# A hybrid decoder layer on one core: the order of VectorE's convolutions and answers, and a first tap on ScalarE

### What is the reference?

```python
def causal_dwconv(x, buf, w, b):              # width 4, on q, k, v (3 x 1024 channels) and on C's input
    xc = jnp.concatenate([buf, x], axis=1)
    y = w[0] * xc[:, 0:L]
    for j in range(1, CONV_W):
        y = y + w[j] * xc[:, j:j + L]
    return y if b is None else y + b, xc[:, L:]

def gated_delta_chunked(q, k, v, g, beta, S0):   # 8 heads
    ...
    A = jnp.where(strict, bi * jnp.einsum('bhtd,bhsd->bhts', ki, ki) * gam, 0.0)
    sol = lax.linalg.triangular_solve(eye + A, rhs, left_side=True, lower=True, unit_diagonal=True)
    ...

proj = jnp.einsum('bld,de->ble', rmsnorm(x, g_mix_pre), w_in)       # 2048 x 8208
qkv, buf_b_new = causal_dwconv(concat(bq, bk, bv), buf_b, b_conv_w, None)
qb, kb, vb = split(silu(qkv))
# ... three head groups, output projection, then a SwiGLU feed-forward with 2048 x 5632 matrices
```

### What was edited?

In rounds 0 to 3 the three convolutions stood at places 6 and 7, 9 and 10, and 12, four taps each on VectorE. Now they stand behind the mixer's step at places 10, 11 and 12, and VectorE computes only taps 1 to 3; the first tap (a product with a scale) is ScalarE's (`first_tap`), at place 4 for the first group and right behind the SiLU of the convolution before it for the other two. SiLU moves from places 7, 11, 14 to 11, 12, 14. In rounds 1 to 4 VectorE's answer to a level's first product, at places 6 to 9, moves from behind the low half of the place to ahead of it (`b_answer`, called by `ahead`). The semaphore of the raw columns now counts three for each convolution of these rounds.

```diff
+            def first_tap(n, slot):                       # ScalarE
+                act.wait_ge(raw_q, 3 * n + 2)
+                if not isinstance(n, int) or n > 0:
+                    act.wait_ge(silu_done, 2 * n)
+                for t in range(2):
+                    last = A(conv[:, t], xraw[:, slot, t, 0:CW], scale=convw[:, slot, t, 0:1])
+                last.then_inc(raw_q, 1)
...
-                    if kind == "b" and pos in (7, 11, 14):
+                    if kind == "b" and pos == 4:
+                        first_tap(3 * r, 0)
+                    if kind == "b" and pos in (11, 12, 14):
+                        i = (11, 12, 14).index(pos)
...
-                        silu_conv(3 * r + q - 1, q - 1)
+                        silu_conv(3 * r + i, i)
+                        if i < 2:
+                            first_tap(3 * r + i + 1, (i + 1) % 2)
...
             def convolve(n, slot, base, bias=None, taps=range(CONVW)):
-                if 0 in taps:
-                    dve.wait_ge(raw_q, 2 * n + 2)
-                    after(silu_done, 2 * n)
+                if bias is None:
+                    dve.wait_ge(raw_q, 3 * n + 3)
+                else:
+                    dve.wait_ge(raw_q, 2 * n + 2 + 3 * B_ROUNDS)
+                    dve.wait_ge(silu_done, 2 * n)
...
+            def b_answer(pos, n):                         # VectorE
+                if 6 <= pos <= 9:
+                    dve.wait_ge(mx["x"], 6 * n + pos - 5)
+                    dve.transpose(YT, ps[:, 4, 0:P]).then_inc(mx["xc"], 1)
+                    tt(XM.rearrange("p r (x t) -> p r x t", x=4),
+                       wide(ps[:, 4, P:2 * P].rearrange("p (r t) -> p r t", r=4)), by_block, mul).then_inc(mx["xc"], 1)
...
                 if 6 <= pos <= 9:                         # in b_step
                     l = pos - 4
-                    dve.wait_ge(mx["x"], 6 * n + l - 1)
-                    dve.transpose(YT, ps[:, 4, 0:P]).then_inc(mx["xc"], 1)
-                    tt(XM.rearrange("p r (x t) -> p r x t", x=4),
-                       wide(ps[:, 4, P:2 * P].rearrange("p (r t) -> p r t", r=4)), by_block, mul).then_inc(mx["xc"], 1)
...
-            def round_(r, kind, mixer, fin, before=lambda pos: None):
+            def round_(r, kind, mixer, fin, before=lambda pos: None, ahead=lambda pos: None):
                 for pos in range(SLOTS):
+                    ahead(pos)
                     if not isinstance(r, int) or SLOTS * r + pos + AHEAD >= RING:
                         lo(SLOTS * r + pos + AHEAD, (pos + AHEAD) % RING)
                     q = pos // 4
                     before(pos)
-                    if kind == "b" and pos == 12:
-                        chained[0] = 2 * CV
-                        convolve(3 * r + 2, 0, 3 * CV * r)
                     mixer(pos)
...
-                    if kind == "b" and pos in (6, 7, 9, 10):
-                        if pos in (6, 9):
-                            chained[0] = CV * (q - 1)
-                        convolve(3 * r + q - 1, q - 1, 3 * CV * r,
-                                 taps=range(0, 2) if pos in (6, 9) else range(2, CONVW))
+                    if kind == "b" and pos in (10, 11, 12):
+                        i = pos - 10
+                        chained[0] = TAPS * i
+                        convolve(3 * r + i, i % 2, 3 * TAPS * r, taps=range(1, CONVW))
```

More of the change, by code:

```diff
@@ L1425, in round_ @@
                         silu_conv(12 + i, i, ACT.Copy)
-                    if kind == "b" and pos in (7, 11, 14):
+                    if kind == "b" and pos == 4:
+                        first_tap(3 * r, 0)
+                    if kind == "b" and pos in (11, 12, 14):
+                        i = (11, 12, 14).index(pos)
                         if not isinstance(r, int) or r > 0:
                             act.wait_ge(mx["nrm"], 2 * r)
-                            if pos == 14:
+                            if i == 2:
                                 act.wait_ge(mx["us"], 6 * r)
-                        silu_conv(3 * r + q - 1, q - 1)
+                        silu_conv(3 * r + i, i)
+                        if i < 2:
+                            first_tap(3 * r + i + 1, (i + 1) % 2)
                     if prev and pos == 1:
@@ L1778, in convolve @@
                         x = xraw[:, slot, t, j:j + CW]
-                        if j == 0 and bias is not None:
+                        if j == 0:
                             ins = tsc(conv[:, t], x, w, bias[:, t:t + 1], mul, add)
-                        elif j == 0:
-                            ins = tsc(conv[:, t], x, w, None, mul)
                         else:
@@ L1793, in level_mask, with wide @@
                 return tt(AL, AT[:, :, :], masks[:, l, :].unsqueeze(1).broadcast_to([P, 4, P]), mul)
+            by_block = blk[:, :].unsqueeze(1).broadcast_to([P, 4, 4]).unsqueeze(3).broadcast_to([P, 4, 4, 32])
+            def wide(a):
+                return a.unsqueeze(2).broadcast_to([P, 4, 4, 32])
+            def b_answer(pos, n):
[4 more added lines that the diff above has]
+                       wide(ps[:, 4, P:2 * P].rearrange("p (r t) -> p r t", r=4)), by_block, mul).then_inc(mx["xc"], 1)
             def b_step(pos, n):
@@ L1872, in b_step @@
                     l = pos - 4
-                    by_block = blk[:, :].unsqueeze(1).broadcast_to([P, 4, 4]).unsqueeze(3).broadcast_to([P, 4, 4, 32])
-                    wide = lambda a: a.unsqueeze(2).broadcast_to([P, 4, 4, 32])
-                    dve.wait_ge(mx["x"], 6 * n + l - 1)
-                    dve.transpose(YT, ps[:, 4, 0:P]).then_inc(mx["xc"], 1)
-                    tt(XM.rearrange("p r (x t) -> p r x t", x=4),
-                       wide(ps[:, 4, P:2 * P].rearrange("p (r t) -> p r t", r=4)), by_block, mul).then_inc(mx["xc"], 1)
                     if l < LEVELS - 2:
@@ L2044, in _ @@
             CV = 3
-            def round_(r, kind, mixer, fin, before=lambda pos: None):
+            TAPS = 2
+            def round_(r, kind, mixer, fin, before=lambda pos: None, ahead=lambda pos: None):
                 for pos in range(SLOTS):
+                    ahead(pos)
                     if not isinstance(r, int) or SLOTS * r + pos + AHEAD >= RING:
@@ L2058, in round_ @@
                         chained[0] = CV * i
-                        convolve(12 + i, i, 12 * CV, params[:, C_BIAS + 2 * i:C_BIAS + 2 * i + 2])
-                    if kind == "b" and pos in (6, 7, 9, 10):
-                        if pos in (6, 9):
-                            chained[0] = CV * (q - 1)
-                        convolve(3 * r + q - 1, q - 1, 3 * CV * r,
-                                 taps=range(0, 2) if pos in (6, 9) else range(2, CONVW))
+                        convolve(12 + i, i, 3 * B_ROUNDS * TAPS, params[:, C_BIAS + 2 * i:C_BIAS + 2 * i + 2])
+                    if kind == "b" and pos in (10, 11, 12):
+                        i = pos - 10
+                        chained[0] = TAPS * i
+                        convolve(3 * r + i, i % 2, 3 * TAPS * r, taps=range(1, CONVW))
                     if pos == 15 and fin is not None:
@@ L2093, in _ @@
             dve.wait_ge(st_dve, 34)
-            round_(1, "b", lambda pos: b_step(pos, 0), (0, 4, B_NORM))
+            round_(1, "b", lambda pos: b_step(pos, 0), (0, 4, B_NORM), ahead=lambda pos: b_answer(pos, 0))
             with dve.Fori(2, B_ROUNDS) as r:
-                round_(r, "b", lambda pos: b_step(pos, r - 1), (r - 1, 2 * r + 2, B_NORM))
-            round_(4, "a", lambda pos: b_step(pos, 3), (3, 10, B_NORM))
+                round_(r, "b", lambda pos: b_step(pos, r - 1), (r - 1, 2 * r + 2, B_NORM),
+                       ahead=lambda pos: b_answer(pos, r - 1))
+            round_(4, "a", lambda pos: b_step(pos, 3), (3, 10, B_NORM), ahead=lambda pos: b_answer(pos, 3))
             round_(5, "a", lambda pos: a_step(pos, 4, 0), (4, 0, A_NORM))
```

### Where does the old version spend its time?

One profiled execution on the slowest core, in us unless ns is written; L12 is line 12 of the kernel. 1 busy time (PEld: TensorE's weight loads), 2 busy tenths in 40 slices (PEclk: granted clock), 3 DMA queues, 4 the chain that ended last, 5 costly groups with the idle time before them and its releaser, 6 DMA issues.

```text
span 1387.3 us, 28222 instructions
## 1 busy us (share of the span) xinstructions
PE 1360.2 (98%) x11459; PEld 1322.4 (95%) x11459; DVE 843.9 (61%) x1210; ACT 678.7 (49%) x948; POOL 72.2 (5%) x154
## 2 busy tenths in 40 slices
PE   9998989899999999999999999999999999999998
PEld 6997979798999999999999999999999999999998
DVE  5678777878597976476555555555555544444443
ACT  6454646556575685465444444444444434443333
POOL 4010201010201010200000000000000000000000
PEclk9999999999999999999999999999999999999999
DMA  6463635455466446645655555555655555555552
GB/s 211 134 180 95 198 111 152 135 150 165 150 183 194 145 148 205 187 133 160 206 179 182 177 181 179 181 180 181 181 181 181 181 180 180 179 180 180 182 182 79
DMA packets 225255, 234.10 MB, mean 169 GB/s; under 512 B 10443, under 2 KB 220526, under 8 KB 224900
## 3 DMA queue, kind: packets, MB, share of 16 engines
q1 hardware_dynamic: 220500, 218.86, 51.1%
q0 software_dynamic: 4672, 14.04, 3.5%
HBM read 223.45 MB, written 9.65 MB: 168 GB/s over the span
## 4 chain that ended last, share of the span: by engine, by line
PE 87%; DVE 7%; ACT 3%; issue 2%; DMA 1%; SPq 0%; ACTq 0%; POOL 0%; DVEq 0%
PE ps L641 26%; PE ps L642 26%; PE ps L643 26%; DVE w_lo L1638 2%; DVE conv L1784 1%; ACT w_hi L1180 1%; PE ps L941 1%; PE ps L760 1%; DMA xtok<-in_x_prompt_dram 1%; PE ps L770 1%; PE ps L1129 1%; PE ps L667 0%; DVE rs L1877 0%; PE ps L796 0%; PE ps L849 0%
## 5 line engine op out<-in xcount | busy, mean ns | idle before, releaser
L1638 DVE TENSOR_TENSOR w_lo<-raw,w_hi 128x1024 fp32r<-128x1024 f32 x408 | 499.7, 1227 | 434.8 <-ACT w_hi L1180 433.0
L1180 ACT ACTIVATE w_hi<-raw 128x1024 fp32r<-128x1024 f32 x408 | 431.0, 1059 | 554.5 <-PE ps L643 549.0
L641 PE MATMUL ps<-act_hi,w_hi 128*128 128x264 f32 x2296 | 665.6, 290 | 0.7 <-DVE act_lo L1652 0.4
L642 PE MATMUL ps<-act_lo,w_hi 128*128 128x264 f32 x2296 | 652.4, 284 | 0.0
L643 PE MATMUL ps<-act_hi,w_lo 128*128 128x264 f32 x2296 | 651.5, 284 | 0.0
L641 PEld LDWEIGHTS ps<-act_hi,w_hi 128*128 128x128 f32 x2296 | 433.1, 189 | 8.7 <-issue 6.1
L642 PEld LDWEIGHTS ps<-act_lo,w_hi 128*128 128x128 f32 x2296 | 433.6, 189 | 1.2
L643 PEld LDWEIGHTS ps<-act_hi,w_lo 128*128 128x128 f32 x2296 | 432.3, 188 | 0.0
L642 PE MATMUL ps<-hid_lo,w_hi 128*128 128x264 f32 x696 | 197.8, 284 | 0.0
L641 PE MATMUL ps<-hid_hi,w_hi 128*128 128x264 f32 x696 | 197.7, 284 | 0.0
L643 PE MATMUL ps<-hid_hi,w_lo 128*128 128x264 f32 x696 | 197.6, 284 | 0.0
(11 more groups left out here) (386 smaller groups left out, 1064.6 us busy)
## 6 DMA issues: line engine op xcount, KB each, us to landing
raw<-in_w_in_dram SPq DMA_DIRECT2D x112, 512.0 KB, 3.7
raw<-in_w_gate_dram SPq DMA_DIRECT2D x88, 512.0 KB, 3.5
raw<-in_w_up_dram SPq DMA_DIRECT2D x88, 512.0 KB, 3.5
raw<-in_w_down_dram SPq DMA_DIRECT2D x88, 512.0 KB, 4.4
raw<-in_w_out_dram SPq DMA_DIRECT2D x32, 512.0 KB, 3.5
out_dram<-Ss POOLq DMA_DIRECT2D x12, 512.0 KB, 5.2
Ss<-in_state_gdn_dram POOLq DMA_DIRECT2D x8, 512.0 KB, 6.6
xtok<-in_x_prompt_dram SPq DMA_DIRECT2D x2, 1024.0 KB, 6.0
```

The costliest lines, as they stand in the source:

```text
L641: pe.matmul(out, wh, x_hi[:, kk], start=(kk == begin), stop=False)
L642: pe.matmul(out, wh, x_lo[:, kk], start=False, stop=False)
L1180: return act.activation(out, in_, f, **kw)
L1638: tt(w_lo[:, slot], raw[:, slot], w_hi[:, slot].bitcast(F32), sub).then_inc(lo_done, 1)
```

### How fast was the old version?

| what | value |
|---|---|
| time, median of 3 | 1389.5 us (1389.03 to 1390.3) |
| profiled execution: its time, its span | 1389.01 us, 1387.3 us |
| TensorE busy (matmul) | 1360.2 us, 98% of the span |
| VectorE, ScalarE busy | 843.9 us (61%), 678.7 us (49%) |
| chain that ended last | PE 87%, DVE 7%, ACT 3% |
| granted clock over the span | 0.997 |

### Faster or slower?

The edit saved 1.2% of the run time.

The changed kernel takes 1372.74 us (median of 4, 1372.63 to 1374.23) against 1389.35 us: 16.6 us less, a ratio of 0.9884 with a 95% interval of 0.987 to 0.9897. The forecast was 1378 us, between 1373.5 and 1383.5 us.

A forecast was written before the change was run, and what follows sets the result against it. TensorE was taken to set the time nearly everywhere, so only its idle time could come back: 13.2 us of wait plus 3.4 us of clock, 16.6 us, less 5 us of allowances, gave 11.6 us: 1378 us, between 1373.5 and 1383.5 us.

The forecast's parts named there:

- one wait: A level's second product on TensorE waits for VectorE's spread copy: 13.2 us in all, ten times, up to 2.9 us.
- 9.7 us: Rounds 1 to 3, against round 4 without convolutions: the convolutions alone are worth 3 x 3.2 = 9.7 us.
- The clock: TensorE's granted clock in rounds 1 and 2, 0.98 and 0.97: another 3.4 us if long stands made it fall.
- 5 us of allowances: Subtracted from 16.6 us: 2 us for fuller places and ScalarE's taps, 1.5 us for round 0, 1.5 us for late answers.
- the most to be had: Upper limit of the gain in the whole kernel: 13.2 us of wait plus 3.4 us of clock, 16.6 us.
- places 10 to 12: VectorE about 3 us a round fuller, using up 3.11 us idle at place 13; shares 2 us with ScalarE's taps.
- 1.5 us for round 0: Allowance for round 0, where the tables come later: a loss of 1.5 us.
- answers still late: Allowance for VectorE's answers that would still come late: a loss of 1.5 us.
- ScalarE's taps ahead of its copies: Taps stand ahead of copies for the last products; with level 7's second answer, 0.6 us a round, 2 us in all.
- The route to the other side: ScalarE waits at places 11 and 12, TensorE stands over 5 us a round, clock falls: 1394 us; slower had 0.03.

### Why the prediction named the right cause and still fell 5 us short

**The main cause: stands of TensorE for VectorE's answers within a level.** The prediction said that TensorE's idle time in the mixing rounds was nearly all one wait, of the second product of a level for VectorE's spread copy, and that both halves of the change take it away. In the profiled executions that wait went from 13.2 us to nothing, and TensorE's idle time from 4.5 to 0.5 us in each of the three rounds that have both a mixer and convolutions. The whole kernel went from 1389.35 to 1372.74 us. With only the answers ahead it took 1380.57 us, with only the convolutions behind the levels 1376.05 us. The convolutions' place is thus the larger part, as the prediction had it from round 4, which has no convolutions: it read 9.7 us there, and with that part alone the idle time of the three rounds fell by 9.7 us; the rest of its 13.1 us is the clock, 2.9 us, and round 0.

**The clock: 2.9 us where 3.4 us was counted, and its cause not shown.** The prediction added 3.4 us, if the clock fell because of the stands. These windows of the kernel before, behind the long stand of rounds 1, 2 and 3, show the granted clock (third from the end of a line):

```profile
128.00:132.00 4.00, 4.00 (x36) 3.60 (x33) 2.77 (x6) 1.16 (x4) 0.00 (x0) 0.67 0.45 131
202.00:206.00 4.00, 4.00 (x30) 3.31 (x31) 2.71 (x7) 1.33 (x5) 0.00 (x0) 0.57 0.53 142
276.00:280.00 4.00, 4.00 (x48) 3.52 (x41) 3.33 (x7) 1.52 (x5) 0.00 (x0) 1.00 0.55 143
```

After stands of 2.93 and 2.87 us it fell for a few us to its lower level, 1.2 GHz of 2.4; in round 3, after one of 2.86 us, it did not. The first view shows the two stands that were not shown before (rounds 1 and 3), the others matmuls of round 2 and of round 3:

```profile
127.37 0.66 PE L849 MATMUL ps<-rs,sq 128*32 128x128 f32 x8 [2.93 <-DVE rs L1877]
...
275.73 0.43 PE L849 MATMUL ps<-rs,sq 128*32 128x128 f32 x8 [2.86 <-DVE rs L1877]
```

```profile
202.81 0.42 PE L643 MATMUL ps<-act_hi,w_lo 128*128 128x264 f32 x1
203.03 0.42 PE L641 MATMUL ps<-act_hi,w_hi 128*128 128x264 f32 x1
```

```profile
276.43 0.28 PE L643 MATMUL ps<-act_hi,w_lo 128*128 128x264 f32 x1
276.55 0.28 PE L641 MATMUL ps<-act_hi,w_hi 128*128 128x264 f32 x1
```

Matmuls start 0.22 us apart at the lower level and 0.12 us at the full one. The Trainium skill, "TensorE: Matmul & The Clock Gate", Part 1, has a state of 1.2 GHz for an idle engine and one of 2.4 GHz for a busy one; the trace agrees, with 0.22 us between matmuls right behind a stand in round 2 and 0.12 us in round 3. What the falls cost is the excess of busy time in rounds 1 and 2 over round 3: (69.67 - 68.24) + (69.73 - 68.24) = 2.9 us. That the stands caused them is not shown by a kernel with the stands and a steady clock; it rests on the two falls right behind the longest stands and on none in these rounds where stands were at most 1.6 us. Against a rule by length speak the long stand without a fall and two shorter stands with one: 1.70 us in round 0 of the kernel with the first tap computed three times at place 10 (granted clock 0.57 from 84 to 88 us), and 1.51 us near the start of the changed kernel's profiled execution (0.57 from 12 to 16 us).

**The step that failed: 5 us of allowances that were not charged.** The prediction took the most to be had, 16.6 us, and subtracted 2 us for places 10 to 12, 1.5 us for round 0 and 1.5 us for answers still late. Measured, each is nothing or a gain:

- Places 10 to 12. VectorE was charged with about 3 us more a round, to be met by 3.11 us of idle time at place 13. That idle time was indeed used up: VectorE's wait behind it, 9.2 us in the three rounds before, is not among its waits after. But TensorE did not stand for it. The term was sized from the wrong place: the deadline is the last answer of level 7, at place 11. In the changed kernel, around that answer, in round 2:

```profile
204.28 2.91 DVE L1798 SCALAR_TENSOR_TENSOR conv<-xraw,convw,conv 128x288 f32<-128x288 f32 x6
...
207.10 1.22 DVE L1652 TENSOR_TENSOR w_lo<-raw,w_hi 128x1024 fp32r<-128x1024 f32 x1
...
208.24 0.40 DVE L1916 TENSOR_TENSOR TT<-TT,ps 64x256 f32<-64x256 f32 x1
...
208.98 0.60 PE L871 MATMUL ps<-vb,TT 128*128 128x128 f32 x4
```

The answer ends at 208.64 us and TensorE's weight load for line 871 begins at 208.86 us: in time by 0.2 us. With all four taps on VectorE the stand there was 0.26 us, and with 1.37 us more work at place 10 it was 1.61 us. So the danger that was priced exists, but its threshold lies beyond the changed kernel, by 0.2 us as read here and by 0.4 us as read from the stand that 0.64 us more work brought (0.64 - 0.26), and ScalarE's first tap, 0.6 us less for VectorE at that place, is what keeps the kernel on the good side.

- ScalarE's taps ahead of its copies cost nothing: TensorE has no wait for ScalarE among those of the changed kernel from 0 to 470 us, and with the taps back on VectorE it was slower, 1376.46 us. By the Trainium skill, "ScalarE: Activation LUTs", Rules for kernel authors, a plain multiply belongs on VectorE, which is up to about three times as fast per element in bf16. For these float32 taps the traces agree on the faster engine, 0.36 us for a first tap on VectorE against 0.53 us on ScalarE, but here VectorE's time was what TensorE waited for and ScalarE had idle time, so the slower engine was the better place.

- Round 0 did not lose 1.5 us but gained 0.8 us. The prediction had the tables (of the gates' decay) come later; they came sooner, and TensorE's wait for them in the kernel before vanished:

```profile
PE ps L985 <- DVE gz L1684: 1.2, 1, 1.2
```

Ahead of the tables VectorE now has one convolution and not two, and begins the last of their writes 29.3 us after its copy of the gate columns, where it was 32.0 us. That is the order of the convolutions and not the taps: with all four taps on VectorE it was 29.9 us. But in that kernel round 0 did lose, 52.87 us against 51.81 us before, since TensorE stood for VectorE's copies behind the last two convolutions: a loss of 1.1 us where 1.5 us was feared, in another kernel and by another wait.

- Answers still late: none. At place 6, the tightest, the answer in the changed kernel ends at 183.62 us and TensorE takes it at 183.85 us:

```profile
182.97 0.65 DVE L1819 TENSOR_TENSOR rs<-ps,blk 128x512 f32<-128x512 f32 x1
...
183.85 0.43 PE L849 MATMUL ps<-rs,sq 128*32 128x128 f32 x8
```

With the answer behind the low half it was 0.9 us late here, 3.6 us in four rounds.

**The sum again.** Idle time of rounds 1 to 3, 12.0 us; clock, 2.9 us; round 4, 0.8 us; round 0, 0.8 us: 16.5 us of the 16.6 us measured. That the whole came to just what the prediction held to be the most is partly luck: the clock gave 0.5 us and the stands 0.4 us less than it had, and round 0, which it had as a loss, 0.8 us more than nothing. The route to the other side (ScalarE waiting at places 11 and 12 until TensorE stands 5 us a round) did not occur: the chain that ended last spends 4% on VectorE where it spent 7%, and 92% on TensorE where it spent 87%.

### What carries over to other kernels?

On an engine that works in order, ask of each piece what stands behind it, not what it costs: a convolution of 1.9 us between two levels held VectorE's answer, and through ScalarE's SiLU the high half, the low half and the next level too. Charge an allowance for a fuller stretch only after comparing the end of the work with the instant at which the bounding engine takes it. Here the price under that threshold was zero, and beyond it work was paid nearly in full (1.35 of 1.37 us).

### What was not expected of the hardware?

Almost equal stands of 2.93, 2.87 and 2.86 us in three identical rounds brought two falls of TensorE's clock and one escape, and the falls made those rounds 1.4 and 1.5 us longer. No fall is seen in rounds 1 to 3 of the changed kernel or of the four variants measured beside it, whose stands there are 1.6 us at most. Yet the clock fell in two other places behind shorter stands, of 1.70 and 1.51 us, so neither a length that brings a fall nor one that is safe can be read from these traces.
